# A trunk step with its constants in one transfer, an earlier first norm, re-spaced adaLN chunks and idle TensorE products

## The diff under test

It does these things:

- All constants but the list `tok_u` and the pooling weights come from one array `pack` of 128 rows of 839 numbers, in one transfer; with those two that is 3 transfers for `const_in` where there were 19.
- The first norm's sum is taken ahead of chunk 6, its spread ahead of chunk 7, in bank 4 (`RMS_BANK`), and VectorE's multiplications and ScalarE's root stand ahead of job 1's modulation.
- The adaLN events of the attention are placed by a running cost of the units (2, 3, 4, 5, 4 for the tiles) instead of three of four. Chunk 27 moves from unit 0 to unit 2, chunk 28 from 2 to 7, chunk 32 from 9 to 16, chunk 47 from 33 to 36. The stores still stand after the fill of chunk 31.
- In the routing TensorE turns all row tiles ahead of the ranks, and SP fills units 4 and 5 only once the third gather has landed (`first_in`).
- `keep_clock` issues products of the identity with itself, whose results nobody reads: 8 ahead of the first mixer, 10 + 2 + 6 around the three later norms, 16 after the lists, 40 ahead of the final gather's products.
- In the last output block of layer 1, VectorE's split of the first expert weights stands ahead of its wait for the block.

```diff
-PLACES += [("a", u) for u in range(len(UNITS)) if u % 4 < 3]
+A_COST = [(2, 3, 4, 5, 4)[i] for i, _ in UNITS]
+A_STEP = 0.95 * sum(A_COST) / sum(1 for _ in EVENTS[len(PLACES) - 3:])
+PLACES += [("a", u) for u in range(len(UNITS)) if sum(A_COST[:u + 1]) // A_STEP > sum(A_COST[:u]) // A_STEP]
...
+        RMS_BANK = (4, 6, 6, 6)
...
-        CONSTS = 19
+        CONSTS = 3
...
-            for dst, src in ((cs, "cs"), (ptab, "ptab"), (glat, "g_lat"), (pscale, "pool_scale"), (iota8, "iota8"), (before, "before"),
-                             (econst, "econst"), (tok_id, "tok_id"), (tok_u, "tok_u"), (fold, "fold"), (iota, "iota")):
-                sp.dma_start(dst[:], d[src]).then_inc(const_in, 16)
...
+            sp.dma_start(pack[:], d["pack"]).then_inc(const_in, 16)
+            sp.dma_start(tok_u[:], d["tok_u"]).then_inc(const_in, 16)
...
-                if n == ADA_AT["a", 2][0][1] + 3:
+                if n == FIRST_A + 4:
                     store_caches(0)
...
                     sp.wait_ge(rows_stored, 16 * NT)
+                    sp.wait_ge(first_in[GRP_T - 1], 16)
...
+            def keep_clock(bank, count):
+
+                for _ in range(count):
+                    pe.matmul(PS[:, bank, 0:P], ident[:], ident[:], start=True, stop=True)
+
             def rms_sum(n):
 
                 ssum = rstd_d if n == 2 else rstd
-                if n < 2:
-                    pe.wait_ge(mod_done, 2 if n == 0 else ADA_JOBS)
+                if n == 1:
+                    pe.wait_ge(mod_done, ADA_JOBS)
+                if n == 2:
+                    pe.wait_ge(acc_done, KD * N_DENSE_PARTS - 2)
+                    keep_clock(0, 10)
+                elif n:
+                    pe.wait_ge(x_done, KD * (n // 2) + KD - 2)
+                    keep_clock(4, 10)
                 pe.wait_ge(ssum_done, (KD - 1) * ROUNDS[n + 1])
...
                 mm.then_inc(ms_done, 1)
+                if n:
+                    keep_clock(0 if n == 2 else 4, 2)
+
+            def rms_spread(n):
+
                 pe.wait_ge(rinv_done, n + 1)
...
                 mm.then_inc(rb_done, 1)
+                if n:
+                    keep_clock(0 if n == 2 else 4, 6)
...
-                row_tile(2)
+                for t in range(2, NT):
+                    row_tile(t)
                 pe.wait_ge(picked_done, 1)
...
                 mm.then_inc(rank_done, 1)
-                row_tile(3)
-                row_tile(4)
                 for g in range(GRP_T):
                     list_tile(g)
+                pe.wait_ge(rows_copied, NT)
+                keep_clock(4, 16)
...
+                pe.wait_ge(weighed, 1)
+                keep_clock(6, 40)
                 pe.wait_ge(weighed, 2 * NT)
...
             for n in range(2 * ADA_PARTS):
+                if n == 2 * ADA_PARTS - 2:
+                    rms_sum(0)
+                if n == 2 * ADA_PARTS - 1:
+                    rms_spread(0)
                 ada_chunk(n)
                 if n % ADA_PARTS == ADA_PARTS - 1:
                     ada_turn(n // ADA_PARTS)
+            keep_clock(2, 8)
...
             squares(0)
+            norm_root(0)
             ada_rows(1)
...
+                    if l == 1 and m == KD - 1:
+                        split_unit(0, 0)
                     dve.wait_ge(y_done, KD * l + m + 1)
...
-                    if l == 1 and m == KD - 1:
-                        split_unit(0, 0)
...
                 sum_squares(0, m)
+            norm(0)
             modulation(1)
```

More of the change, by code:

```diff
@@ L1 @@
+import math
 from contextlib import ExitStack
@@ L112 @@
 DIFF_AT = {u: b for b, u in enumerate((8, 14, 20, 26))}
+FIRST_A = next(n for (kind, n), at in zip(EVENTS, STEPS) if kind == "chunk" and at[0] == "a")
 ADA_AT = {step: [e for e, at in zip(EVENTS, STEPS) if at == step] for step in STEPS}
+PACK = (("cs", (2, NT, ROPE)), ("ptab", (POOL_G, 16)), ("glat", (DEPTH, 3)), ("pscale", (DEPTH, POOL_G)), ("iota8", (1, N_EXP)), ("before", (1, P)),
+        ("econst", (3, N_EXP)), ("tok_id", (1, NT)), ("fold", (1, N_EXP)), ("iota", (1, P)), ("grow", (DEPTH, 2, ROPE)), ("br", (1, N_EXP)),
+        ("g96", (DEPTH, 2)))
+PACK_AT = {name: sum(math.prod(q) for _, q in PACK[:i]) for i, (name, _) in enumerate(PACK)}
+PACK_W = sum(math.prod(q) for _, q in PACK)
 def build(nc, d, o):
@@ L141, in build, with packed @@
         eps = sb("eps", [P, 1])
-        cs = sb("cs", [P, 2, NT, ROPE])
-        ptab = sb("ptab", [P, POOL_G, 16])
-        gmix = sb("gmix", [P, DEPTH, 2, KD])
-        glat = sb("glat", [P, DEPTH, 3])
-        g96 = sb("g96", [QK, DEPTH, 2])
-        grow = sb("grow", [P, DEPTH, 2, ROPE])
-        pscale = sb("pscale", [P, DEPTH, POOL_G])
-        br = sb("br", [P, N_EXP])
+        pack = sb("pack", [P, PACK_W])
+        def packed(name):
+            q = dict(PACK)[name]
+            v = pack[:, PACK_AT[name]:PACK_AT[name] + math.prod(q)]
+            if len(q) == 3:
+                return v.rearrange("p (a b c) -> p a b c", a=q[0], b=q[1])
+            return v.rearrange("p (a b) -> p a b", a=q[0]) if q[0] > 1 else v
+        cs, ptab, glat, pscale, iota8, before, econst, tok_id, fold, iota, grow, br = [packed(name) for name, _ in PACK[:-1]]
+        g96 = packed("g96")[0:QK]
+        gmix = sb("gmix", [P, DEPTH, 2, KD])
         logit = sb("logit", [P, NT, N_EXP])
@@ L963, in squares, with norm_root @@
                         split_unit(0, m - 6)
+            def norm_root(n):
+                act.wait_ge(ms_done, n + 1)
+                act.activation(rms[:, 0, :], PS[0:NORM_T, RMS_BANK[n], 0:NORM_N], ACT.Sqrt, bias=eps[0:NORM_T, :], scale=1.0 / D).then_inc(rms_done, 1)
             def norm(n):
@@ L1630, in _ @@
                 sum_squares(0, m)
+            norm(0)
             modulation(1)
             for l in range(DEPTH):
-                norm(2 * l)
+                if l:
+                    norm(2 * l)
                 if l == 0:
@@ L1846 @@
     }
-    arrays.update(constants())
+    consts = constants()
+    g96 = np.zeros((P, DEPTH, 2), np.float32)
+    g96[0:NOPE] = np.stack([a["g_qn_nope"], a["g_kn_nope"]], -1).transpose(1, 0, 2)
+    consts.update(glat=np.concatenate([cols(a["g_q_lat"]), cols(a["g_kv_lat"])], 1).transpose(2, 0, 1), g96=g96,
+                  grow=np.tile(np.stack([a["g_qn_rope"], a["g_kn_rope"]], 1)[None], (P, 1, 1, 1)),
+                  pscale=cols(a["pool_scale"]).transpose(2, 0, 1), br=np.tile(a["b_router"][0][None], (P, 1)))
+    arrays["pack"] = np.concatenate([consts.pop(name).reshape(P, -1) for name, _ in PACK], 1)
+    arrays.update(consts)
     arrays = {f"in_{k}": np.ascontiguousarray(v) for k, v in arrays.items()}
```

35 lines of the change are left out of this document (12 added, 23 removed).

## The computation

```python
def trunk_layer(x, c, pos0, ckv_past, kr_past, pool_hist, p, ffn):
    mod = jax.nn.silu(c) @ p['w_ada'] + p['b_ada']
    sh1, sc1, g1, sh2, sc2, g2 = [m[:, None, :] for m in jnp.split(mod, 6, axis=-1)]
    h = rms_norm(x, p['g_mix']) * (1.0 + sc1) + sh1
    y, ckv_new, kr_new, pool_new = token_mixer(h, pos0, ckv_past, kr_past, pool_hist, p)
    x = x + g1 * y
    h = rms_norm(x, p['g_ffn']) * (1.0 + sc2) + sh2
    x = x + g2 * ffn(h)
...
def moe_swiglu(h, w_router, b_router, wg, wu, wd):
    logits = (h @ w_router).astype(jnp.float32) + b_router.astype(jnp.float32)
    top_v, top_i = lax.top_k(logits, TOP_K)
...
        out = out + comb[..., e:e + 1] * swiglu(h, wg[e], wu[e], wd[e])
```

## Baseline

| | |
|---|---|
| median of 3 runs | 1786.27 us (1785.67 to 1791.25) |
| profiled execution | 1789.22 us, span 1787.6 us |
| mean granted TensorE clock | 0.954 of full speed |
| TensorE busy | 1663.8 us (93%) |
| VectorE, ScalarE busy | 771.7 us (43%), 661.1 us (37%) |
| TensorE on the chain that ended last | 86% of the span |
| moved by DMA | 297.96 MB, mean 167 GB/s |

### Profiler output for the unedited kernel

One profiled execution on the slowest core, in us unless ns is written; L12 is line 12 of the kernel. 1 busy time (PEld: TensorE's weight loads), 2 busy tenths in 40 slices (PEclk: granted clock), 3 DMA queues, 4 the chain that ended last, 5 costly groups with the idle time before them and its releaser, 6 DMA issues.

```text
span 1787.6 us, 24018 instructions
## 1 busy us (share of the span) xinstructions
PE 1663.8 (93%) x9571; PEld 1370.7 (77%) x9572; DVE 771.7 (43%) x1147; ACT 661.1 (37%) x947; POOL 120.5 (7%) x157
## 2 busy tenths in 40 slices
PE   5799899899999999989999968999999989999995
PEld 2356567699999999965687747888977867789875
DVE  2142352433234232334362243543357868733384
ACT  2234332232222222233542123442256666522361
POOL 0000110000000000010020022010010001100012
PEclk6899999899999999999989978999999989999997
DMA  8546960222312222120093236562369989933485
GB/s 313 203 151 233 325 230 27 91 71 80 121 48 71 95 89 85 67 45 9 23 325 104 94 119 194 177 241 90 132 224 352 365 299 353 344 121 125 142 315 172
DMA packets 91982, 297.96 MB, mean 167 GB/s; under 512 B 17256, under 2 KB 53240, under 8 KB 67384
## 3 DMA queue, kind: packets, MB, share of 16 engines
q1 hardware_dynamic: 84368, 269.73, 43.0%
q0 software_dynamic: 7472, 26.24, 3.9%
HBM read 267.28 MB, written 28.67 MB: 166 GB/s over the span
## 4 chain that ended last, share of the span: by engine, by line
PE 86%; DMA 4%; issue 3%; ACT 3%; DVE 2%; SPq 2%; ACTq 0%; POOL 0%; DVEq 0%; POOLq 0%
PE PS L874 30%; PE PS L720 24%; PE PS L711 7%; PE PS L571 4%; PE PS L544 3%; PE PS L651 3%; DMA big<-in_ada 2%; PE PS L674 2%; PE PS L514 2%; PE PS L599 1%; PE PS L663 1%; PE PS L823 1%; ACT w_hi L1134 1%; PE PS L594 1%; PE PS L902 1%
## 5 line engine op out<-in xcount | busy, mean ns | idle before, releaser
L1521 DVE TENSOR_TENSOR w_lo<-big,w_hi 128x2048 fp32r<-128x2048 f32 (+1 forms) x146 | 307.7, 2115 | 120.9 <-ACT w_hi L1134 119.1
L1134 ACT CAST w_hi<-big 128x2048 fp32r<-128x2048 f32 (+1 forms) x146 | 256.8, 1768 | 83.6 <-PE PS L874 83.6
L874 PE MATMUL PS<-w_hi,hg_hi 128*128 128x512 f32 (+1 forms) x624 | 240.6, 386 | 11.1 <-ACT big L1170 5.7
L874 PE MATMUL PS<-w_hi,hg_lo 128*128 128x512 f32 (+1 forms) x624 | 234.6, 376 | 1.5 <-issue 1.5
L874 PE MATMUL PS<-w_lo,hg_hi 128*128 128x512 f32 (+1 forms) x624 | 234.6, 376 | 0.0
L720 PE MATMUL PS<-h_hi,dw_hi 128*128 128x288 f32 x688 | 203.4, 296 | 3.9 <-DVE h_lo L1240 3.9
L720 PE MATMUL PS<-h_hi,dw_lo 128*128 128x288 f32 x688 | 203.5, 296 | 0.0
L720 PE MATMUL PS<-h_lo,dw_hi 128*128 128x288 f32 x688 | 203.3, 296 | 0.0
L941 ACT CAST dw_hi<-big 128x1024 fp32r<-128x1024 f32 (+1 forms) x75 | 70.1, 935 | 269.2 <-PE PS L720 269.2
L1235 DVE TENSOR_TENSOR dw_lo<-big,dw_hi 128x1024 fp32r<-128x1024 f32 (+1 forms) x75 | 81.2, 1083 | 180.8 <-ACT dw_hi L941 180.8
L874 PEld LDWEIGHTS PS<-w_hi,hg_hi 128*128 128x128 f32 x624 | 118.8, 190 | 30.7 <-issue 12.4
(11 more groups left out here) (232 smaller groups left out, 2440.1 us busy)
## 6 DMA issues: line engine op xcount, KB each, us to landing
big<-in_e_w SPq DMA_DIRECT2D x98, 1024.0 KB, 6.2
big<-in_ada SPq DMA_DIRECT2D x48, 1024.0 KB, 6.5
big<-in_e_w SPq DMA_DIRECT2D x48, 768.0 KB, 6.5
big<-in_w_gu SPq DMA_DIRECT2D x22, 1024.0 KB, 4.9
y_slots<-zeros SPq DMA_DIRECT2D x1, 15360.0 KB, 63.3
big<-in_w_dn SPq DMA_DIRECT2D x8, 1408.0 KB, 6.0
big<-in_w_o SPq DMA_DIRECT2D x8, 1024.0 KB, 8.1
y_slots<-big POOLq DMA_DIRECT2D x3, 1536.0 KB, 6.3
```

What stands on the lines that cost most here:

```text
L874: mm = pe.matmul(PS[:, first_bank + t, 0:cols], x_, w_, start=(k == 0 and r == 0), stop=(k == last and r == 2))
L1134: act.copy(w_hi[:, u % 3, 0:w], expert_ring[:, u % MOE_SLOTS, 0:w]).then_inc(hi_done, 1)
L1521: dve.tensor_tensor(w_lo[:, u % 3, 0:w], expert_ring[:, u % MOE_SLOTS, 0:w], w_hi[:, u % 3, 0:w].bitcast(F32), ALU.subtract).then_inc(lo_d ...
```

## A guess before measuring

TensorE, busy 93% of the span, was taken to bound the kernel, with time gained only from its waits and low clock. Terms of 4.0 + 0 + 5.3 + 8.9 + 13.0 + 2.2 = 33.4 us gave 1753 us, range 1743 to 1768.

## Timing with the edit

The kernel now needs 1.6% less time.

The changed kernel takes 1756.69 us in the median of four runs (1753.74 to 1759.35); the kernel before, measured beside it, takes 1785.97 (1781.34 to 1791.25). The ratio is 0.9835, with a 95% interval of 0.9803 to 0.9867: 29 us less. Forecast were 1753 in a range of 1743 to 1768. The profiled executions stand at 1789.22 and 1756.06, so 33.2 us apart, and the sum of the terms was 33.4. That sum came out so well partly because misses cancelled. The table cuts both executions at the same instructions of TensorE. A stretch runs from the start of its first instruction to the start of the next stretch; the two attentions and the experts end with the end of their last product. Its rows add up to the end of the last products, at 1782.65 us before and 1749.47 after.

The account below looks back on a forecast made before the run.

Parts of the forecast that it names:

- Constants: Start of the kernel: one transfer for the constants fills the DMA's idle stretch, chunk 8 sooner, 4.0 us gained (3 to 5).
- rival with small packets: Start: the slow DMA stretch comes from the small transfers the pack replaces, not the mask; 6.3 us more, 1747; chance 0.05.
- twelve go on: Start: the mask's transfer holds four DMA engines and the other twelve continue, by the skill's rule; 315 GB/s against 88 traced.
- First norm: Start: taking the norm ahead of job 1 lies under chunk 8's wait, so 0 us gained; 0 to 2 without that cover.
- Attention: Layer 0's attention: spreading the chunks removes chunk 32's wait and the low clock behind it, 5.3 us net (0 to 7.3).
- 2.0 set against them: Start of layer 0's attention: with chunks moved out it becomes more like layer 1's low start, 2.0 us lost (0 to 7).
- Norms: Norms 1 to 3: idle products keep the clock high and VectorE's split moves ahead; 8.9 us gained (-2.5 to 11).
- rival that put all of this at zero: Whole kernel: the clock does not follow the idle products, so its gains vanish and they cost about 4 us; 1766; chance 0.17.
- Routing: Router to expert products: earlier gathers, with weights held back, land in 5.9 us; 13.0 us gained (5 to 15.5).
- they start at about 1058.5 and end before the first landing: Routing: the 16 idle products, costing 6.9 us at low clock, are done before the first gathered rows land at 1064.9.
- rival of slow gathers: Routing: gathers take 9 to 14 us by themselves, so only 5.8 us of earlier issue stay; 1760; chance 0.12.
- End: Last products: forty idle products during the wait for gathered rows let them run at high clock, 2.2 us gained (-5.8 to 2.9).

Follow-up runs that it names:

- the repeated change: The changed kernel run and profiled once more with nothing altered, as the measure for the other experiments: median 1756.6 us, ratio 0.9812 to the kernel before.

## Review

### Why the prediction was right, and where it missed

1. **Constants.** Mechanism right. The profile gave 5.2 us at chunk 8, and putting the constants apart cost 4.8. The premise that the slow stretch is the mask's held, as the later mask shows. The rival with small packets is out. The Trainium skill's rule from "DMA: Bandwidth & Descriptors" (section on why a DMA increments its semaphore by 16), by which a 4-row transfer runs on four engines, may hold for where its packets go. But "twelve go on", which the prediction drew from it, isn't what happens: beside the mask the whole core moved 72 GB/s from 38 to 44, without it 417 from 36 to 42. What I missed was the conclusion: with the mask moved as well, chunk 8 came at 50.28 for 60.75, 10.5 us sooner.
2. **First norm.** 0, as forecast. The 1.5 us between chunk 8 and the first scores were not in the sum.
3. **Attention.** 6.8 in place of 5.3. The wait and the low clock behind it were right (8.3 by the experiment that brings them back). The 2.0 set against them (for three chunks left in the first eight units; it is two and a turn) did not come in the profile, and in two of eleven executions it came with 2.6. The row it rested on, layer 1's low start, is no measure of layer 0.
4. **Norms.** The moved split was right, 2.0. The clock's part was 6.9 in the forecast, and 5.4 to 8.1 by the table: 1.4 for norm 1, 3.2 for norm 2, and 3.5 for norm 3 where the clock held, 0.8 where it did not. The step that failed is the premise that idle products hold the clock each time or never; in norm 3 they did in four of eleven. The rival that put all of this at zero was wrong: without them the run is 5.8 us longer. The bounds -2.5 and 11 don't follow from their own parts: three norms at 2 us each give 2.05 - 6 = -4, and the upper ones add up to 12.9. Measured, split and clock together gave 7.4 to 10.1, within either.
5. **Routing.** 10.8 in place of 13.0. The issue of the first gather and the landings of the first and the last were right within 0.5 us, counted from the logits. The failed step is "they start at about 1058.5 and end before the first landing". That is 8.5 us behind the logits, and they started 11.2 behind them, after list products of 4.6 us; they ran at the low level for 6.0 us and held up the first turn by 2.4. The prediction's own price had said so: 1058.5 + 6.9 is 1065.4, past the landing at 1064.9. With four of them the stretch gains 13.0 in one execution and 11.8 in another. The rival of slow gathers was wrong: they take 5.1 us alone and 10.9 beside the weights.
6. **End.** 0.8 in place of 2.2, and 0 by the experiment without them. The forty products ended at 1730.86, just as the last products began, though the first rows were there at about 1729.8, by my estimate: before, the first of these gathers was issued at 1755.47 and read at 1762.17, 6.7 us later, and now it was issued at 1723.07. They had started 3.3 us into the wait, as forecast, but took 12.3 us instead of 11.5. By the prediction's own prices, 0.435 and 0.208, forty that are low for half to two thirds take 12.9 to 14.4 us, so the overrun was in its numbers. What the clock gave back, the queue in front took: against the run without them, the repeated change started its last products 1.8 us later and did them in 1.8 us less.
7. **Experts.** Not in the sum: -2.2 in the profile. It is the wait in the middle of the loop, between the last product of one half and the first of the next, that has no releaser in the changed kernel's profile; without it the experts took 659.3 us before and 659.1 after. It was 3.51 + 1.49 us in before, and 6.4 to 7.6 in most changed kernels:

```profile
1406.45 0.79 PE L898 MATMUL PS<-w_hi,hg_hi 128*128 128x512 f32 x1 [7.43 <-issue]
```

```profile
1437.24 0.79 PE L874 MATMUL PS<-w_hi,hg_hi 128*128 128x512 f32 x1 [3.51 <-DVE w_lo L1521]
```

ScalarE and TensorE both stand still there while the DMA moves 276 GB/s. The program jumps back at this place, from the first round of its loop over the experts to the second. In each of the fourteen executions the packet records have two packets of 8 KB of the instruction queue q14 here; in the changed kernel they come at 1402.7, and TensorE goes on 3.4 us after their end. That points to code that is being loaded. It was not tested, and what they wait for stays open.

That the total came within 4 us of 1753 is owed to the long terms (1, 3, 5 and the split), each near its value, and to misses that cancelled: 2.2 at the routing, 2.2 in the experts and 1.4 at the end on one side, 1.2, 1.5, 1.5, 0.7 and 1.1 in the upper rows of the table on the other. The last part is luck.

### What to carry to other kernels

Ask of each transfer with few long rows what it does to those beside it; moving this one in the queue was worth 7.2 us at the first scores, packing 17 others 4.1. Put idle products where the engine idles for a microsecond ahead of full work, a handful of them, and never in front of something that may already be there: their count is a cost at the low level. A gather on the path wants the DMA for itself, and the weights behind it can wait as long as they are needed later.

### What the runs showed that I had not expected

- One transfer of four rows of 45 KB takes the whole core's DMA down to 72 GB/s for 6 us, where 414 follow; an 8 KB packet beside it takes 1.55 us in place of 0.31.
- The granted clock isn't a function of the work alone: norm 3 ran at 1.00 in four of eleven executions and at 0.50 in seven, 17.0 against 19.7 us, with the same instructions.
- Seven products of 128 x 128, put into two idle times of under 1 us, came with a stretch of attention 6.7 us shorter in both profiles that have them, and in one of the twelve without. Sixteen behind the lists and forty at the end gave nothing.
